# Pool halo as one full-band matmul over a second tile, and weight loads issued after activation loads

## The edit

The two narrow products of each group become one 128x128 product with a matrix `bandh` over a second tile `UH`. `UH` holds rows 64 to 127 of the tile before, rows 0 to 31 of the tile after, and zeros between, set once; it is loaded from DRAM next to `UB`, which loses its two neighbor tiles. In stage 1 the loads of the first four tiles of x are issued first, and all weight loads wait for them. In stage 3 the weight loads wait for the first chunk's activations. One buffer of x is dropped (five to four).

```diff
+                def p1_weights(xdeps):
+                    for cb in range(4):
+                        S.op('gpsimd', lambda e, cb=cb: e.dma_start(out=Wk[:, :, cb * 256:(cb + 1) * 256],
+                                                                   in_=w_in_v[:, :, 3072 + cb * 256:3072 + (cb + 1) * 256]),
+                             reads=(xdeps if cb == 0 else []), writes=[('Wk', cb)], dma=('wk', cb))
...
+                    S.op('gpsimd', lambda e: e.dma_start(out=bandh[:], in_=bandh_d), writes=['band'], dma='c7')
+                    S.op('gpsimd', lambda e: e.dma_start(out=bandhl[:], in_=bandhl_d), writes=['band'], dma='c7')
...
-                NX = 5
+                NX = 4
...
+                for j in range(chunks[0][1]):
+                    p1_load(0, j)
+                p1_weights([('X', tile_xs[(0, j)]) for j in range(chunks[0][1])])
                 for j in range(chunks[0][1]):
                     p1_front(0, j)
...
-            UB = [sb(es, 'UB%d' % i, [128, 6, D], BF16) for i in range(2)]
+            UB = [sb(es, 'UB%d' % i, [128, 4, D], BF16) for i in range(2)]
+            UH = [sb(es, 'UH%d' % i, [128, 4, D], BF16) for i in range(2)]
+            for i in range(2):
+                S.op('vector', lambda e, i=i: e.memset(UH[i][:], 0.0), writes=[('UH', i)])
...
+                jlo = 1 if first else 0
+                if jlo < nt:
+                    S.op('sync', lambda e, cs=cs, t0=t0, nt=nt, jlo=jlo: e.dma_start(
+                        out=UH[cs][64:128, jlo:nt, :], in_=tiles_v(t0 - 1 + jlo, t0 - 1 + nt)[64:128]),
+                         reads=[('u_d', tt) for tt in range(t0 - 1 + jlo, t0 - 1 + nt)], writes=[('UH', cs)], dma=('UH', cs))
...
+                jhi = nt - 1 if last else nt
+                if jhi > 0:
+                    S.op('sync', lambda e, cs=cs, t0=t0, jhi=jhi: e.dma_start(
+                        out=UH[cs][0:32, 0:jhi, :], in_=tiles_v(t0 + 1, t0 + 1 + jhi)[0:32]),
+                         reads=[('u_d', tt) for tt in range(t0 + 1, t0 + 1 + jhi)], writes=[('UH', cs)], dma=('UH', cs))
...
                         S.op('tensor', lambda e, pb=pb, j=j, cs=cs, cc=cc, g=g, bc=bc: e.matmul(
-                            banks[pb][:, j * 128:(j + 1) * 128], UB[cs][:, j + 1, cc * 128:(cc + 1) * 128], bc[:, g, :],
+                            banks[pb][:, j * 128:(j + 1) * 128], UB[cs][:, j, cc * 128:(cc + 1) * 128], bc[:, g, :],
                             start=True, stop=False), reads=[('UB', cs), 'band'], writes=[PS(pb)])
-                        S.op('tensor', lambda e, pb=pb, j=j, cs=cs, cc=cc, g=g, is_last_tile=is_last_tile: e.matmul(
-                            banks[pb][:, j * 128:j * 128 + 8], UB[cs][64:128, j, cc * 128:(cc + 1) * 128], bandp[64:128, g, :],
-                            start=False, stop=is_last_tile), reads=[('UB', cs), 'band'], writes=[PS(pb)])
-                        if not is_last_tile:
-                            S.op('tensor', lambda e, pb=pb, j=j, cs=cs, cc=cc, g=g: e.matmul(
-                                banks[pb][:, j * 128 + 120:j * 128 + 128], UB[cs][0:32, j + 2, cc * 128:(cc + 1) * 128],
-                                bandn[0:32, g, :], start=False, stop=True), reads=[('UB', cs), 'band'], writes=[PS(pb)])
+                        S.op('tensor', lambda e, pb=pb, j=j, cs=cs, cc=cc, g=g, bh=bh: e.matmul(
+                            banks[pb][:, j * 128:(j + 1) * 128], UH[cs][:, j, cc * 128:(cc + 1) * 128], bh[:, g, :],
+                            start=False, stop=True), reads=[('UH', cs), 'band'], writes=[PS(pb)])
...
             p3_load(0)
+            for cb in range(8):
+                src0 = 1024 if cb < 4 else 5120
+                S.op('gpsimd', lambda e, cb=cb, src0=src0: e.dma_start(
+                    out=Wg[:, :, cb * 256:(cb + 1) * 256],
+                    in_=w_in_v[:, :, src0 + (cb % 4) * 256:src0 + (cb % 4 + 1) * 256]),
+                     reads=([('HT3', 0), ('UB', 0), ('UH', 0), ('AB', 0)] if cb == 0 else []), writes=[('Wg', cb)], dma=('wg', cb))
```

More of the change, by code:

```diff
@@ L151, in build_program @@
     bandcl_d = dt('bandcl', [128, 4, 128], F32, 'ExternalInput')
-    bandp_d = dt('bandp', [128, 4, 8], F32, 'ExternalInput')
-    bandn_d = dt('bandn', [128, 4, 8], F32, 'ExternalInput')
+    bandh_d = dt('bandh', [128, 4, 128], F32, 'ExternalInput')
+    bandhl_d = dt('bandhl', [128, 4, 128], F32, 'ExternalInput')
     invc_d = dt('invc', [128, 4, 128], F32, 'ExternalInput')
@@ L179, in build_program @@
         bandcl = sb(top, 'bandcl', [128, 4, 128], BF16)
-        bandp = sb(top, 'bandp', [128, 4, 8], BF16)
-        bandn = sb(top, 'bandn', [128, 4, 8], BF16)
+        bandh = sb(top, 'bandh', [128, 4, 128], BF16)
+        bandhl = sb(top, 'bandhl', [128, 4, 128], BF16)
         invc = sb(top, 'invc', [128, 4, 128], F32)
@@ L207, in build_program @@
                 Wvu = sb(es, 'Wvu', [128, KC, 2048], BF16)
[L208 to L223, removed]
+                def p1_weights(xdeps):
[3 more added lines that the diff above has]
+                             reads=(xdeps if cb == 0 else []), writes=[('Wk', cb)], dma=('wk', cb))
+                    for cb in range(4):
+                        src0 = 4096 if cb < 2 else 0
+                        S.op('gpsimd', lambda e, cb=cb, src0=src0: e.dma_start(
+                            out=Wvu[:, :, cb * 512:(cb + 1) * 512],
+                            in_=w_in_v[:, :, src0 + (cb % 2) * 512:src0 + (cb % 2 + 1) * 512]),
+                             writes=[('Wvu', cb)], dma=('wvu', cb))
+                    S.op('gpsimd', lambda e: e.dma_start(out=bandc[:], in_=bandc_d), writes=['band'], dma='c7')
+                    S.op('gpsimd', lambda e: e.dma_start(out=bandcl[:], in_=bandcl_d), writes=['band'], dma='c7')
+                    S.op('gpsimd', lambda e: e.dma_start(out=bandh[:], in_=bandh_d), writes=['band'], dma='c7')
+                    S.op('gpsimd', lambda e: e.dma_start(out=bandhl[:], in_=bandhl_d), writes=['band'], dma='c7')
+                    S.op('gpsimd', lambda e: e.dma_start(out=Wp[:], in_=w_pool_v), writes=['Wp'], dma='wp')
@@ L255, in build_program, with p1_load @@
                 tile_sc = {}
-                def p1_front(ci, j):
+                tile_xs = {}
+                def p1_load(ci, j):
                     t0, nt = chunks[ci]
@@ L260, in p1_front @@
                     xs = st['xcnt'] % NX; st['xcnt'] += 1
+                    tile_xs[(ci, j)] = xs
+                    S.op('sync', lambda e, xs=xs, t=t: e.dma_start(out=X[xs][:], in_=xall[t * 128:(t + 1) * 128, :]),
+                         writes=[('X', xs)], dma=('X', xs))
+                def p1_front(ci, j):
+                    if (ci, j) not in tile_xs:
+                        p1_load(ci, j)
+                    xs = tile_xs[(ci, j)]
                     sc = st['scnt'] % 8; st['scnt'] += 1
                     tile_sc[(ci, j)] = sc
-                    S.op('sync', lambda e, xs=xs, t=t: e.dma_start(out=X[xs][:], in_=xall[t * 128:(t + 1) * 128, :]),
-                         writes=[('X', xs)], dma=('X', xs))
                     S.op('scalar', lambda e, xs=xs, sc=sc: e.activation(out=junk[:], in_=X[xs][:], func=AF.Square,
@@ L650, in build_program @@
             Wo = sb(es, 'Wo', [128, 16, 1024], BF16)
[L651 to L659, removed]
             fgb = sb(es, 'fgb', [128, D], F32)
@@ L696, in p3_load @@
                      reads=[('hT_d', t0)], writes=[('HT3', cs)], dma=('HT3', cs))
[L697 to L702, removed]
@@ L703, in p3_load @@
-                if first:
[L704 to L707, removed]
+                tiles_v = lambda a, b: u_d[a * 128:b * 128, :].rearrange('(a p) f -> p a f', p=128)
@@ new lines, in p3_load @@
+                S.op('sync', lambda e, cs=cs, t0=t0, nt=nt: e.dma_start(out=UB[cs][:, 0:nt, :], in_=tiles_v(t0, t0 + nt)),
+                     reads=[('u_d', tt) for tt in range(t0, t0 + nt)], writes=[('UB', cs)], dma=('UB', cs))
+                jlo = 1 if first else 0
[3 more added lines that the diff above has]
+                         reads=[('u_d', tt) for tt in range(t0 - 1 + jlo, t0 - 1 + nt)], writes=[('UH', cs)], dma=('UH', cs))
@@ new lines, in p3_load @@
+                if first:
+                    S.op('sync', lambda e, cs=cs: e.dma_start(out=UH[cs][112:128, 0, :], in_=u_d[MT * 128:MT * 128 + 16, :]),
+                         reads=[('u_d', MT)], writes=[('UH', cs)], dma=('UH', cs))
+                    S.op('sync', lambda e, cs=cs: e.dma_start(out=UH[cs][64:112, 0, :], in_=u_d[MT * 128 + 16:MT * 128 + 64, :]),
+                         reads=[('u_d', MT)], writes=[('UH', cs)], dma=('UH', cs))
+                jhi = nt - 1 if last else nt
[3 more added lines that the diff above has]
+                         reads=[('u_d', tt) for tt in range(t0 + 1, t0 + 1 + jhi)], writes=[('UH', cs)], dma=('UH', cs))
@@ L722, in p3_compute @@
                         bc = bandcl if is_last_tile else bandc
```

(36 more changed lines are left out.)

## The program it belongs to

```python
POOL_WINDOWS = (2, 4, 8, 16)
def pool_mixer(u, w_pool, pool_scale):
    ...
    start = t[:, None] - w[None, :] // 2
    lo = jnp.clip(start, 0, L)
    hi = jnp.clip(start + w[None, :], 0, L)
    win_sum = cs[:, hi, gidx, :] - cs[:, lo, gidx, :]
    count = (hi - lo).astype(jnp.float32)[None, :, :, None]
    pooled = (win_sum / count - ugf).astype(u.dtype)
    mixed = jnp.einsum('blgc,gcd->blgd', pooled, w_pool).reshape(B, L, D_POOL)
    return mixed * pool_scale

def mixer_layer(x, norm_g, w_in, w_pool, pool_scale, rpb, meta_bias, w_out):
    h = rms_norm(x, norm_g)
    proj = h @ w_in                       # u, g_pool, q, k, v, g_na
    pool_out = pool_mixer(u, w_pool, pool_scale) * jax.nn.silu(g_pool)
    na_out = neighborhood_attention(q, k, v, rpb, meta_bias) * jax.nn.silu(g_na)
    return x + jnp.concatenate([pool_out, na_out], axis=-1) @ w_out
```

## Baseline

| what | value |
|---|---|
| median of 2 runs | 2380.05 us |
| lowest, highest | 2325.46, 2434.63 us |
| profiled execution, its own time | 2328.99 us |
| its span on the slowest core | 2327.5 us |
| PE busy in the span | 2119.8 us (91%) |
| DVE, ACT busy | 1227.9 us (53%), 934.5 us (40%) |
| granted TensorE clock, 1362 to 1377 us | 0.50 |
| granted TensorE clock, 1550 to 2300 us | 0.92 |
| DMA share, 0 to 58 us | 0.89 |
| DMA share, 1325 to 1362 us | 0.93 |

### One profiled run, no edit

How to read it: one execution, slowest core, us unless ns; L and a number is a source line. 1 busy time by engine, 2 the same in 40 slices (tenths; PEclk the granted TensorE clock), 3 DMA queues, 4 the chain that set the end, 5 groups by cost and what they waited for, 6 DMA issues and landing times. The chain is left out here.

```text
span 2327.5 us, 48542 instructions; the slowest of 8 cores (2304.8 to 2327.5 us)
## 1 busy us (share of the span) xinstructions
PE 2119.8 (91%) x16824; PEld 1131.2 (49%) x16824; DVE 1227.9 (53%) x2516; ACT 934.5 (40%) x1763; POOL 188.3 (8%) x300
## 2 busy tenths in 40 slices
PE   0599989999977999999999759999999999999998
PEld 0244434444443666666666534454545554555445
DVE  0233443333324888888888624554555445554554
ACT  0224332222214888888889612222222222222222
POOL 1011112112110000000000100000000000000000
PEclk9999999999998999999999769988998899999999
DMA  8555565333336332443332196123321333033201
GB/s 114 145 166 157 174 161 171 139 141 126 107 97 156 100 108 76 114 129 111 111 110 88 54 222 192 39 93 136 136 71 66 136 136 110 31 133 136 100 30 58
DMA packets 156653, 272.28 MB, mean 117 GB/s; under 512 B 59440, under 2 KB 83376, under 8 KB 151808
## 3 DMA queue, kind: packets, MB, share of 16 engines
q1 hardware_dynamic: 106496, 158.56, 22.2%
q0 software_dynamic: 49920, 110.61, 16.3%
HBM read 193.70 MB, written 93.01 MB: 123 GB/s over the span
## 5 line engine op out<-in xcount | busy, mean ns | idle before, releaser
L554 ACT ACTIVATE sb_PT<-bank 128x512 bf16<-128x512 f32 (+2 forms) x1000 | 498.6, 621 | 48.3 <-DVE sb_PT L571 33.3
L326 PE MATMUL bank<-sb_Wvu,sb_HT 128*128 128x512 bf16 x1632 | 372.9, 388 | 0.0
L798 PE MATMUL bank<-sb_Wo,sb_MIX 128*128 128x512 bf16 x1600 | 350.5, 381 | 4.9 <-DMA sb_Wo<-w_out 4.9
L571 DVE TENSOR_TENSOR sb_PT<-sb_PT,sb_EB 128x512 bf16<-128x512 bf16 x632 | 256.4, 422 | 66.7 <-ACT sb_PT L554 42.8
L326 PEld LDWEIGHTS bank<-sb_Wvu,sb_HT 128*128 128x128 bf16 x1632 | 160.9, 100 | 190.9 <-issue 17.1
L798 PEld LDWEIGHTS bank<-sb_Wo,sb_MIX 128*128 128x128 bf16 x1600 | 156.5, 98 | 193.2 <-issue 9.2
L498 PE MATMUL bank<-sb_HT,sb_Wq 128*128 128x512 bf16 (+1 forms) x832 | 191.9, 375 | 21.0 <-DMA sb_HT<-hT_s 21.0
L547 PE MATMUL bank<-sb_QT,sb_KR 64*128 64x128 bf16 x3200 | 196.3, 220 | 15.5 <-ACT sb_PT L554 9.8
L749 PE MATMUL bank<-sb_HT,sb_Wg 128*128 128x512 bf16 (+1 forms) x832 | 210.1, 400 | 0.0
L584 PE MATMUL bank<-sb_VR,sb_PT 128*128 128x65 bf16 x3200 | 192.3, 197 | 0.0
L770 PE MATMUL bank<-sb_HT,sb_Wg 128*128 128x512 bf16 (+1 forms) x832 | 189.3, 371 | 0.0
(11 more groups left out here) (91 smaller groups left out, 2273.1 us busy)
## 6 DMA issues: line engine op xcount, KB each, us to landing
sb_X<-xall SPq DMA_DIRECT2D x51, 512.0 KB, 5.8
sb_XR<-xall SPq DMA_DIRECT2D x50, 512.0 KB, 5.2
y<-sb_O POOLq DMA_DIRECT2D x50, 512.0 KB, 4.0
sb_HT<-hT_s SPq DMA_DIRECT2D x24, 1024.0 KB, 6.3
sb_UB<-u_s SPq DMA_DIRECT2D x9, 1536.0 KB, 12.1
v_s<-sb_Vs POOLq DMA_DIRECT2D x51, 260.0 KB, 2.4
kT_s<-sb_KTs POOLq DMA_DIRECT2D x51, 256.0 KB, 6.6
u_s<-sb_Us POOLq DMA_DIRECT2D x51, 256.0 KB, 2.4
```

What stands on the lines that cost most here:

```text
L326: S.op('tensor', lambda e, pb=pb, cg=cg, kc=kc, hs=hs, j=j: e.matmul(banks[pb][:, :], HT[hs][:, kc, j * 128:(j + 1) * 128], Wvu[:, kc, cg ...
L554: S.op('scalar', lambda e, nk=nk, b=b, par=par, ps=ps, bk=bl[par]: e.activation(out=PT[ps][0:nk, b, par, :], in_=banks[bk][0:nk, :], func= ...
L571: S.op('vector', lambda e, ein=ein, pin=pin: e.tensor_tensor(out=pin(), in0=pin(), in1=ein(), op=ALU.mult), reads=[('PT', ps, b, par)], wr ...
L798: S.op('tensor', lambda e, po=po, kc=kc, cg=cg, j=j: e.matmul(banks[po][:, :], MIX[:, kc, j * 128:(j + 1) * 128], Wo[:, kc, cg * 512:(cg + ...
```

## Forecast, written ahead of the run

It took TensorE to bound stage 3, except where loads hold it at the start of stages 1 and 3. 2327 - 140 (pool) - 35 (stage 1 start) gave about 2150 us, 8 times in 10 between 2110 and 2205.

## Measured

Faster: a run takes 5.7% less time than it did.

The kernel became faster: the ratio of its time to that of the kernel before is 0.9428, with a 95% interval of 0.9393 to 0.9463.

What follows compares the result with a forecast made beforehand.

Steps and rivals of the forecast that it cites:

- the saving per group: Stage 3 pool: a group of three matmuls took 0.42 us; two full 128x128 products would replace it, 0.055 us each.
- the pool term: Stage 3 pool stretch of each chunk: 13.3 us shrinks by some 9.8, plus about 2 for the clock; 140 us over twelve chunks.
- the clock: Gate matmuls after the pool stretch: about 2 us more saved a chunk if steady full matmuls keep TensorE's clock up.
- The start of stage 1: Loading x first, by some 15 us, brings the second tile's V and u matmuls forward from about 110 us; worth some 35 us.
- the last block of V and u weights: Stage 1 loads: with 48 us of weights following x, this block should land near 73 us.
- the start of stage 3: The 37.7 us wait for u shrinks, but weights begin later and transfers grow by UH; zero, 10 us either way.
- The way to a slower result: Pool: full products cannot hide weight loads, 0.54 instead of 0.42 us a group; 2375 us without the start's gain, chance 0.01.

## Looking back

### Why the prediction was right, and where its terms were off

The time fell, by 136 us where 177 were forecast, and 2193 us lies inside the stated range. The main cause is the merged pool product: it is worth 110 us in the second to thirteenth chunk of stage 3. With the two groups of weight loads put back to their old places and the merge alone left, the kernel still took 2223 us against 2326, and those chunks took 770.1 us, as with the whole change (770.0) and 110 less than before (880.3).

What the merge took away is not a third product but the alternation of heights. In the kernel before, products of 128, 64 and 32 rows followed each other, and a group took 0.37 to 0.45 us. With the same three products widened to 128 rows, by zeros alone, a group took 0.11 us, and the kernel took 2229 us: 97 us less than before without any merging. At one height a weight load begins together with the product before its own; at mixed heights it began only 0.10 to 0.15 us after the start of that product, together with its own. The prediction did not name this. It took the old price from the trace and that of the merged product from transposes of one height, 0.055 us each, and both held: in the second chunk the merged products follow each other every 0.055 us. So the saving per group was right without its cause being known; that a mere widening would give most of it could not be read from the prediction.

The step that was off is the size of the pool term, 140 us where the traces show 110. It counted 9.8 us a chunk for the pool stretch and 2 us for the clock, twelve times. From the first pool product to the first gate matmul the twelve chunks took 153.8 us before and 61.8 after, so the stretches gave 92 us in place of 118. Of the 26 us that are missing, 18.7 are a new wait: TensorE now waits for VectorE in each of the twelve chunks, because the eight pool results fill all eight PSUM banks in 3.6 us while VectorE still finishes the output of the chunk before. With every second result emptied by ScalarE instead, 14.9 us of the wait went, the twelve chunks took 16.5 us less, and the kernel 2178 us. The prediction saw the old stretch only as TensorE work and did not ask who empties the banks when it gets short. Some 6 us more are missing because the last of the twelve chunks has two tiles rather than four; its whole old stretch was 5.2 us. The clock gave 18 us in place of 24, if all that changed outside the stretches is put down to it (726.5 us before, 708.3 after; TensorE has the same products there and waits for nothing). Its 2 us were taken from the second chunk, whose rest got 2.6 us shorter, while in the ninth to twelfth it was 1.2. That the clock would recover was right: over the steady part its granted mean rose from 0.92 to 1.00.

The start of stage 1 was forecast at 35 us and gained 36. That x waited behind the weights and the small constants until 64 us was right, and the last block of V and u weights, forecast near 73 us, let TensorE go on at 76.6. But the prediction counted the gain for putting x first, and the order of the transfers is not what it came from. The loads of `invc` and `invcl` shared a resource name with the band matrices, at the end of the weight queue, and x stood behind them. The new order took that wait away, because the two loads now come ahead of the band matrices. But with nothing but a name of their own for these two, and the weights still first, the kernel before gained 34 to 43 us. The new order of x and weights adds nothing to that; with it the second tile's V and u matmuls even start 7 us later, at 78.8 us instead of 71.7.

At the start of stage 3 the prediction expected no gain, 10 us either way. The reordering lost 10 us: the first chunk took 126.5 us where it took 116.1, and 117.4 with the weights put back ahead and all else as in the new kernel. The wait for u got shorter, 15.9 us instead of 37.7, but 12.5 us for the second tile came behind it. The weights are issued 25 us into the stage (1320.06, with the stage's first load at 1294.80), after a chain of four loads of the second tile, and TensorE then waits for gate weights, 20.1 us, and for output weights, 10.1 us instead of 4.9.

The way to a slower result, a weight load that a full product can't hide, did not come: two full products took 0.11 us a group, and it was the mixed heights that were dear.

### What to carry to other kernels

Small matmuls that alternate between 128, 64 and 32 rows can cost several times what their columns suggest; read the distance from start to start in the timeline and see whether the weight load of each stands beside the product before it. If it doesn't, padding all of them to one height with zeros is a change of a few lines and gave nine tenths of what the merge gave (99 of 110 us). Before transfers are reordered, look for the wait that holds the late one back: here it was a shared resource name, and putting one stream strictly behind the other bought nothing in stage 1 and cost 10 us in stage 3. When TensorE's part of a stretch gets almost four times shorter (13.5 to 3.6 us), ask which engine must empty its banks in the same time.

### What the runs showed of the hardware that was not expected

A product of 64 rows isn't slow by itself. In the attention stage of the kernel before, eight of them follow each other in 1241.27 - 1240.94 = 0.33 us. They come in pairs, on partitions 0 to 63 and 64 to 127, and must overlap in part: eight products of 128 rows and as many columns would take 0.44 us, at 0.055 each.

```profile
1240.94 0.40 PE L547 MATMUL bank<-sb_QT,sb_KR 64*128 64x128 bf16 x8
1241.27 0.30 PE L584 MATMUL bank<-sb_VR,sb_PT 128*128 128x65 bf16 x4
1241.41 0.19 PE L584 MATMUL bank<-sb_VX,sb_PT 80*128 80x65 bf16 x1
1241.44 0.28 PE L584 MATMUL bank<-sb_VR,sb_PT 128*128 128x65 bf16 x4
1241.56 0.20 PE L584 MATMUL bank<-sb_VX,sb_PT 80*128 80x65 bf16 x1
1241.69 0.40 PE L547 MATMUL bank<-sb_QT,sb_KR 64*128 64x128 bf16 x8
```

Nor does every change of height cost. In these lines products of 128 and 80 rows alternate without a price: the 80-row product at 1241.41 is followed by one of 128 rows after 0.03 us. The change from 80 to 64 rows takes 0.13 us (1241.56 to 1241.69). In the pool, a group of 128, 64 and 32 rows with its three changes took 0.37 us, and 0.11 us when all three had 128 rows. Where between 64 and 80 rows the border lies, no run here shows. The attention stage, which the change leaves alone, changes between 64 rows and more all the time, so part of this price is still in the kernel; how much of it could be saved there was not tried.

A product of 8 columns and 128 rows, with its own weight load, took 0.027 us from start to start, half of one of 128 columns.
